# Branch and output projections of a two-layer encoder trunk, from float32 to three float32r passes

## The chip, the cores and the metric

The kernel runs on one core of one Trainium2 chip. The metric is the device time of one execution in microseconds, of the slowest (here the only) core. Trace times are microseconds from the first instruction. TensorE is called PE in the rows, VectorE DVE, ScalarE ACT, GpSimd POOL and SyncE SP.

## The reference

Two layers, each a token-mixer sub-layer and an expert sub-layer, on x of 512 tokens x 1024 channels in float32. What matters here is the end of the mixer and what follows it:

```python
gates = jax.nn.sigmoid(gate_cols + b_gate).reshape(bsz, seq, N_BRANCH, D_MODEL)
y = gates[:, :, 0] * (branches[0] @ w_branch[0])      # branches: 512 x 512 each
for i in range(1, N_BRANCH):
    y = y + gates[:, :, i] * (branches[i] @ w_branch[i])
return y @ w_out                                       # 1024 x 1024
...
x = x + g1 * mix
h = rmsnorm(x, norm2_g[l]) * (1.0 + sc2) + sh2
x = x + g2 * peer_ffn(h, ...)
```

The three branches are sliding-window attention (swa), latent attention (mla) and forgetting attention (fox). The rest of the layer (input projection, attentions, expert retrieval) is not changed.

## The kernel before

All activations lie transposed, 128 channels on the partitions by 512 tokens. Each layer runs through phases: ada, norm1, shared, swa, mla, fox, gates, w_out, norm2, experts. Every engine but SyncE waits at the start of a phase (`enter`) until TensorE, VectorE, ScalarE and GpSimd have all left the one before (`leave`, a drain and one count on a common semaphore). SyncE streams the weights through six slots `W` of 128x1024 float32 (one tile, 512 KB, each); it loads a slot again when `tile_used` says that TensorE is through with the tile in it, and it starts on a phase's tiles only when the last tiles that held its slots are used.

**Two ways to multiply.** `project` (L721) uses float32 operands as they are; the trace shows two PE instructions for each product. `product3` (L709) uses float32r operands split in a high part (rounded) and a low part (the rest) and adds three products: high x high, high x low, low x high. The mixer's input projections and the expert products already use `product3`. In the mixer GpSimd makes the parts of the weights: `split_tile` waits for the tile, rounds it (L1469) and subtracts (L1472) into `W_low`.

**fox** (`pairs`, `attention`, `prepare`, `install`). Four pairs of heads. A pair has 8 units; for each, TensorE makes scores, VectorE a maximum (L1759), ScalarE the exponential (L1219), VectorE a reciprocal (L1769) and a scale from SBUF to SBUF (L1772), TensorE turns the result (L858), ScalarE copies it (L1228), TensorE makes the output (L872). Beside the units of a pair TensorE makes the three projections of the next one. After the units VectorE installs the next pair's operands with six SBUF-to-SBUF copies (L1722, L1726, L1727; L1725 in the first pair only) and the values (L1743); TensorE's scores of the next pair wait for the install. The last pair's output is copied by L1791.

**gates** (L985, L1298, L1869). Four steps of six products g: three branches i = g % 3 for each of two output tiles e = g // 3. A weight tile holds two g, so a step has three tiles (slots 1 to 3). TensorE makes g (4 products of 128x128 by 128x512) into one of two banks, once the g before the last is gated. ScalarE makes the sigmoid of g (L1307) from gate inputs that SyncE loads back from DRAM (L640, two loads of 768 KB a step, each ahead of a weight tile in SyncE's order). VectorE multiplies (L1882, from the bank) and adds (L1886, L1888 into `mixT`). Each step begins with a small VectorE copy of the biases (L1873), for which ScalarE waits.

**w_out** (L999). Two steps of four tiles (slots 1 to 4), eight products each from `mixT`; VectorE scales and adds into xT (L1897).

**norm2** (`stream_norm`, `stream_rms`). ScalarE squares the eight tiles of xT (L1150), TensorE sums them over the partitions with a matrix of ones (L753), ScalarE makes a logarithm (L1152) and an exponential (L1153), each behind a table load, then VectorE scales xT (L1619) and the parts h_hi and h_lo are made for the experts.

Of the kernel before, what the change touches and what calls it, by code (L numbers as in the profile page):

```python
# [43 lines left out]
ds = bass.ds  # L44
# [169 lines left out]
def build_trunk(nc, x_t, stream, vecs, consts, c_t, gate_tiles, z_dram, tab_u, tab_v, u_rows, v_rows, out_t, route_dram, act_dram, layers=LAYERS):  # L214
# [3 lines left out]
    with ctx:  # L218
# [52 lines left out]
        lnv = carve(2 * T, [2, T])  # L271
        qn = carve(2 * T, [2, T])
        rope = carve(2 * T, [2, T])
        q_cur = carve(2 * T, [2, T])
        k_cur = carve(2 * T, [2, T])
        v_cur = carve(T, [TT, 128])
# [61 lines left out]
        with ExitStack() as rounded_memory:  # L338

            def again(name, shape):  # L340
                return rounded_memory.enter_context(nc.sbuf_tensor(name, shape, F32R))

            hL = again("hL", [128, KT, T])
            mix_high = again("mix_high", [128, KT * T])
            arena_high = again("arena_high", [128, ARENA])
            again("hH_place", [128, KT, T])
            gate_low = again("gate_low", [128, STEP_GATES, 1024])
# [5 lines left out]
        query_high = arena_high[:, 9 * T:11 * T]  # L353
        h_lo = sb("h_lo", [128, KT, T], F32R)
# [44 lines left out]
        tile_high = signal("tile_high", {"shared": 7, "swa": 1, "fox": 3})  # L399
        tile_split = signal("tile_split", {"shared": 7, "swa": 1, "fox": 3})  # L400
# [129 lines left out]
        def split_high(stage, n):  # L530
            return query_high if stage == "swa" or (stage, n) == ("shared", 6) else high(n % 3)
# [174 lines left out]
        def _(pe):  # L706
# [49 lines left out]
            def stream_norm(stage, layer):  # L756
                enter(pe, stage, layer)
                if stage == "norm2":
                    for k in range(KT):
                        sum_squares(stage, layer, k)  # L760
                leave(pe)
# [189 lines left out]
            with pe.Fori(0, layers) as layer:  # L951
# [33 lines left out]
                if "gates" in stages:  # L985
                    enter(pe, "gates", layer)
                    with pe.Fori(0, 4) as step:
                        for g in range(6):
                            i = g % 3
# [4 lines left out]
                            last = project(PS[2 + g % 2][:], wb[:, (g % 2) * 512:(g % 2) * 512 + 512], oT[i], kts=4)  # L994
                            last.then_inc((branch_ready if g % 2 == 0 else tile_used).sem, 1)
                    leave(pe)
                if "w_out" in stages:
                    enter(pe, "w_out", layer)
                    with pe.Fori(0, 2) as step:  # L999
                        for n in range(4):  # L1000
                            w = load_wait("w_out", layer, step, n)
                            pe.wait_ge(mixed.sem, earlier(mixed, "w_out", layer, step, n, 4))
                            project(PS[n][:], w, mixT).then_inc(tile_used.sem, 1)
                    leave(pe)
# [136 lines left out]
        def _(act):  # L1141
# [3 lines left out]
            def stream_rms(stage, layer):  # L1145
                chain.begin(stage, layer, 0)
                for k in range(KT):
                    if k >= 2:
                        act.wait_ge(square_sums.sem, square_sums.at(stage, layer, 0, k - 1))
                    fn(sq[:, k % 2, :], xT[:, k, :], ACT.Square).then_inc(squares.sem, 1)  # L1150
                act.wait_ge(square_sums.sem, square_sums.at(stage, layer, 0, KT))
                chain.link(fn(lnv[:, 0, :], NS[:], ACT.Ln, bias=cst("eps"), scale=1.0 / D))  # L1152
                fn(rstd[:, 0, :], lnv[:, 0, :], ACT.Exp, scale=-0.5).then_inc(stream_rstd.sem, 1)  # L1153
                chain.end()

            def stream_norm(stage, layer):
                enter(act, stage, layer)
                if stage == "norm2":
                    stream_rms(stage, layer)
# [109 lines left out]
            with act.Fori(0, layers) as layer:  # L1269
# [28 lines left out]
                if "gates" in stages:  # L1298
                    enter(act, "gates", layer)
                    with act.Fori(0, 4) as step:  # L1300
                        act.wait_ge(bias_copied.sem, bias_copied.at("gates", layer, step, 1))
                        for g in range(6):
# [4 lines left out]
                            fn(sig[:, g % 2, :], z_in[:, g, :], ACT.Sigmoid, bias=gate_b[:, g:g + 1]).then_inc(gate_open.sem, 1)  # L1307
                    leave(act)
                if "w_out" in stages:
                    enter(act, "w_out", layer)  # L1310
                    leave(act)
# [142 lines left out]
        def _(pool):  # L1454
# [4 lines left out]
            with pool.Fori(0, layers) as layer:  # L1459
                for stage in stages:  # L1460
# [72 lines left out]
                    if stage == "fox":  # L1533
                        with pool.Fori(1, PAIRS) as step:
                            for n in range(3):
                                split_tile("fox", step, n)
                    if stage == "experts":
# [49 lines left out]
        def _(dve):  # L1587
# [228 lines left out]
            with dve.Fori(0, layers) as layer:  # L1816
# [52 lines left out]
                if "gates" in stages:  # L1869
                    enter(dve, "gates", layer)  # L1870
                    with dve.Fori(0, 4) as step:
                        chain.begin("gates", layer, step)
                        nc.vector.tensor_copy(gate_b[:, 0:6], V[:, ds(VEC["b_gate"][0] + step * 6, 6)]  # L1873
                                              ).then_inc(bias_copied.sem, 1)
                        for g in range(6):
# [11 lines left out]
                            if i == 2:  # L1887
                                chain.link(tt(y, gated[:, g % 2, :], gated[:, (g - 1) % 2, :], ALU.add))  # L1888
                        chain.end()
# [422 lines left out]
```

## Time and profile before

| | us |
|---|---|
| median of 3 runs | 4165.5 |
| lowest and highest run | 4164.78, 4168.49 |
| span of the profiled execution | 4160.5 |
| gates, layer 1, first to last product | 674.4 to 757.1 |
| w_out, layer 1 | 761.0 to 817.9 |
| gates, layer 2 | 2740.1 to 2822.8 |
| w_out, layer 2 | 2826.8 to 2885.1 |

The times of the runs are device times; the profiled execution has its span, from the first to the last instruction, and no separate device time. In a row of the timeline stand the start, the duration, engine, line, instruction, what it writes and reads, how many instructions are merged, and in brackets how long the engine was idle before it and what released it. A matmul's duration includes its way through the array, so the distance between starts, not the duration, is what one costs in a row of them.

### The profile page before, as it was taken

What the parts mean: (1) busy time and instruction counts of PE and PEld (TensorE: products, weight loads), DVE (VectorE), ACT (ScalarE), POOL (GpSimd) and SP (SyncE); (2) the same over time, 40 slices, a digit from 0 to 9 for tenths busy, and PEclk for the clock granted to TensorE, in tenths of its full rate; (3) what the DMA queues carried; (4) which work ended last, traced back from release to release, by engine and by line L of the source; (5) the groups of instructions that cost most, each with busy time, mean ns of one, the idle gap of its engine ahead of it and who ended that gap; (6) DMA issues with size and microseconds to landing.
All of it is one profiled execution on the core that took longest, in us unless ns stands there. A gap on an engine that the chain in (4) does not pass through costs nothing.

```text
span 4160.5 us, 61961 instructions
## 1 busy us (share of the span) xinstructions
PE 3785.2 (91%) x18366; PEld 3081.0 (74%) x18366; DVE 2706.0 (65%) x5116; ACT 1504.7 (36%) x2412; POOL 1562.3 (38%) x1068
## 2 busy tenths in 40 slices
PE   4788889889999999999948788897999999999998
PEld 3555665389999998888835456653999999988887
DVE  4553333157899868888755543432479998688886
ACT  3224343133444443333333343431334444433332
POOL 2342220045876662222123323200458767522220
PEclk8898999999999999999979999998999999999999
DMA  4341112234779899999634311121447899999995
GB/s 179 127 151 48 58 53 96 78 119 145 252 270 390 344 388 370 356 351 351 242 138 152 127 53 63 60 97 61 138 149 255 298 371 368 383 360 355 355 354 213
DMA packets 340965, 906.71 MB, mean 218 GB/s; under 512 B 28704, under 2 KB 160032, under 8 KB 337312
## 3 DMA queue, kind: packets, MB, share of 16 engines
q1 hardware_dynamic: 215824, 495.33, 33.8%
q0 software_dynamic: 84480, 306.22, 19.9%
q10 hardware_dynamic: 40464, 102.78, 6.3%
q8 instruction: 94, 1.54, 0.1%
q14 instruction: 103, 0.84, 0.1%
HBM read 788.87 MB, written 115.34 MB: 217 GB/s over the span
## 4 chain that ended last, share of the span: by engine, by line
PE 64%; DVE 17%; issue 10%; POOL 3%; ACT 2%; DMA 2%; POOLq 1%; DVEq 1%; ACTq 0%; SPq 0%; PEldq 0%
PE bank L712 16%; PE bank L714 16%; PE bank L713 16%; PE bank L723 8%; DVE arena L2047 3%; PE bank L872 2%; PE bank L843 2%; DVE gathered_rows L1956 2%; DVE arena L2053 2%; DVE arena L1996 1%; POOL u_lo L1543 1%; PE bank L786 1%; DMA W<-stream 1%; PE banks4and L858 1%; DVE arena L1993 1%
## 5 line engine op out<-in xcount | busy, mean ns | idle before, releaser
L1543 POOL TENSOR_TENSOR u_lo<-W,u_hi 128x1024 fp32r<-128x1024 f32 x272 | 688.8, 2534 | 828.4 <-ACT u_hi L1322 825.9
L712 PE MATMUL bank<-h_hi,u_hi 128*128 128x384 f32 (+1 forms) x2176 | 758.8, 349 | 47.3 <-POOL u_lo L1543 47.3
L713 PE MATMUL bank<-h_lo,u_hi 128*128 128x384 f32 (+1 forms) x2176 | 739.6, 340 | 0.0
L714 PE MATMUL bank<-h_hi,u_lo 128*128 128x384 f32 (+1 forms) x2176 | 739.5, 340 | 0.0
L712 PE MATMUL bank<-u_hi,a_hi 128*128 128x512 f32 x1536 | 600.1, 391 | 5.6 <-issue 5.6
L713 PE MATMUL bank<-u_lo,a_hi 128*128 128x512 f32 x1536 | 599.6, 390 | 0.0
L714 PE MATMUL bank<-u_hi,a_lo 128*128 128x512 f32 x1536 | 599.4, 390 | 0.0
L1405 ACT ACTIVATE u_hi<-W 128x1024 fp32r<-128x1024 f32 x256 | 271.7, 1061 | 653.6 <-PE bank L714 635.2
L712 PEld LDWEIGHTS bank<-h_hi,u_hi 128*128 128x128 f32 x2176 | 412.6, 190 | 58.5 <-issue 36.8
L2093 DVE TENSOR_TENSOR u_lo<-W,u_hi 128x1024 fp32r<-128x1024 f32 x256 | 313.7, 1225 | 167.5 <-ACT u_hi L1405 167.4
L713 PEld LDWEIGHTS bank<-h_lo,u_hi 128*128 128x128 f32 x2176 | 412.6, 190 | 5.4
L714 PEld LDWEIGHTS bank<-h_hi,u_lo 128*128 128x128 f32 x2176 | 411.6, 189 | 5.3
L1551 POOL DMA_INDIRECT gathered_rows<-v_rows,arena x192 | 182.9, 952 | 559.2 <-DVE banks4and L2072 537.0
L712 PE MATMUL bank<-hH,mix_high 128*128 128x512 f32 x672 | 297.5, 443 | 82.3 <-POOLq L521 42.1
L1322 ACT ACTIVATE u_hi<-W 128x1024 fp32r<-128x1024 f32 x272 | 287.8, 1060 | 171.3 <-ACT act_out L1336 151.3
L712 PEld LDWEIGHTS bank<-u_hi,a_hi 128*128 128x128 f32 x1536 | 289.4, 188 | 66.4 <-issue 6.2
L713 PEld LDWEIGHTS bank<-u_lo,a_hi 128*128 128x128 f32 x1536 | 289.5, 188 | 60.2
L714 PEld LDWEIGHTS bank<-u_hi,a_lo 128*128 128x128 f32 x1536 | 289.4, 188 | 60.2
L713 PE MATMUL bank<-hL,mix_high 128*128 128x512 f32 x672 | 274.7, 409 | 0.0
L1956 DVE SCALAR_TENSOR_TENSOR gathered_rows<-gathered_rows,banks4and 128x1024 f32<-128x1024 f32 x192 | 231.0, 1216 | 32.2 <-DMA gathered_rows<-u_rows,arena 32.1
L1336 ACT ACTIVATE act_out<-bank 128x384 f32<-128x384 f32 x256 | 125.5, 490 | 343.9 <-PE bank L714 293.4
L2072 DVE SCALAR_TENSOR_TENSOR banks4and<-gathered_rows,arena,banks4and 128x1024 f32<-128x1024 f32 x192 | 246.2, 1282 | 0.0
(209 smaller groups left out, 6346.7 us busy)
## 6 DMA issues: line engine op xcount, KB each, us to landing
W<-tab_u SPq DMA_DIRECT2D x256, 512.0 KB, 4.1
W<-tab_v SPq DMA_DIRECT2D x256, 512.0 KB, 8.5
W<-stream SPq DMA_DIRECT2D x206, 512.0 KB, 4.9
act_scratch<-act_out ACTq DMA_DIRECT2D x256, 192.0 KB, 4.3
route_scratch<-arena ACTq DMA_DIRECT2D x24, 2048.0 KB, 11.8
act_in<-act_scratch SPq DMA_DIRECT2D x64, 768.0 KB, 6.8
g_cur<-route_scratch SPq DMA_DIRECT2D x64, 768.0 KB, 10.8
gate_raw<-gate_tiles POOLq DMA_DIRECT2D x48, 512.0 KB, 3.8
```

The source lines that it names most:

```text
L712: mm(out, w[0], a[0], start=first, stop=False)
L713: mm(out, w[0], a[1], start=False, stop=False)
L714: return mm(out, w[1], a[0], start=False, stop=last)
L723: last = mm(out, w[:, k * pitch + off:k * pitch + off + width], act[:, k, :], start=(k == 0), stop=(k == kts - 1))
L1322: fn(u_parts[0][:, u_buffer(stage, n), :], raw, ACT.Copy).then_inc(col_hi.sem, 1)
L1336: fn(act_out[:, n % 2, :], PS[6 + n % 2][:, 0:DENSE], ACT.Gelu).then_inc(col_read.sem, 1)
L1405: fn(u_parts[0][:, j % 4, :], raw, ACT.Copy).then_inc(col_hi.sem, 1)
L1543: nc.gpsimd.tensor_tensor(u_parts[1][:, b, :], raw, u_parts[0][:, b, :].bitcast(F32), ALU.subtract).then_inc(col_lo.sem, 1)
L1551: nc.gpsimd.indirect_dma_start(gather_slot(k), None, u_rows if k < SPARSE else v_rows, bass.IndirectOffsetOnAxis(ap=row[:, k % SPARSE:k % ...
L1956: stt(gather_slot(k), gather_slot(k), 1.0, pair[:], ALU.mult, ALU.mult, accum_out=dots[:, k:k + 1]).then_inc(row_used.sem, 1)
L2072: stt(pair[:], gather_slot(j), weight[:, ds(step * 8 + j, 1)], pair[:], ALU.mult, ALU.add).then_inc(row_used.sem, 1)
L2093: tt(u_parts[1][:, j % 4, :], raw, u_parts[0][:, j % 4, :].bitcast(F32), ALU.subtract).then_inc(v_lo_done.sem, 1)
```

## The change

In gates and w_out the products become `product3`. Their operands are split as follows, and w_out takes in the squares and sums of norm2.

- The weights of gates and w_out are split by GpSimd's `split_tile`; the high parts go to four rows where hH was. Gates step 0 is split in fox, gates steps 1 to 3 and w_out step 0 in gates, w_out step 1 in w_out.
- The outputs of swa and mla are split by GpSimd in fox, with two instructions of 128x2048 each, once fox's last weight tile is used; the low part replaces the output.
- The output of fox is split at the start of gates: ScalarE copies, VectorE subtracts, 4 of each, 128x512.
- The sums (mixT) are split in gates: ScalarE copies each after the sigmoid of g = 4 or 5, VectorE subtracts both at the end of the step.
- w_out is unrolled; ScalarE squares tile k of xT when it is final, TensorE sums it after the products of tile k + 1, and the logarithm and exponential are made before w_out is left.

```diff
+        branch_low = [arena_high[:, 4 * i * T:4 * (i + 1) * T]... for i in range(3)]
+        branch_high = [hL[:, 0:4, :], hL[:, 4:8, :], arena_high[:, V_CUR_AT:V_CUR_AT + 4 * T]...]
+        mixed_high = arena_high[:, QN_AT:QN_AT + KT * T]...
+        mixed_low = mix_high[:]...
...
         def split_high(stage, n):
+            if stage in ("gates", "w_out"):
+                return hH_rows[:, n * 1024:(n + 1) * 1024]
...
 # TensorE, gates
+                    pe.wait_ge(branches_split, layer * 2 + 2)
...
                             pe.wait_ge(branch_gated.sem, earlier(branch_gated, "gates", layer, step, g, 2))
                             if g % 2 == 0:
-                                wb = load_wait("gates", layer, step, g // 2)
-                            last = project(PS[2 + g % 2][:], wb[...], oT[i], kts=4)
+                                pe.wait_ge(tile_split.sem, tile_split.at("gates", layer, step, n + 1))
+                            if i == 2:
+                                pe.wait_ge(fox_split, layer * 4 + 4)
+                            hi, low = split_high("gates", n), W_low[:, TILES["gates"][1][n], :]
+                            for k in range(4):
+                                c = slice((g % 2) * 512 + k * 128, (g % 2) * 512 + (k + 1) * 128)
+                                last = product3(PS[2 + g % 2][:], [hi[:, c], low[:, c]],
+                                                [branch_high[i][:, k, :], branch_low[i][:, k, :]], k == 0, k == 3)
 # TensorE, w_out
-                            project(PS[n][:], w, mixT).then_inc(tile_used.sem, 1)
+                    pe.wait_ge(sum_split.sem, sum_split.at("gates", layer, 3, 2))
+                    for m in range(KT):
+                        step, n = m // 4, m % 4
+                        pe.wait_ge(tile_split.sem, tile_split.at("w_out", layer, step, n + 1))
...
+                        for k in range(KT):
+                            last = product3(PS[n][:], [hi[:, c], low[:, c]],
+                                            [mixed_high[:, k, :], mixed_low[:, k, :]], k == 0, k == KT - 1)
+                        last.then_inc(tile_used.sem, 1)
+                        if m >= 1:
+                            sum_squares("norm2", layer, m - 1)
+                    sum_squares("norm2", layer, KT - 1)
 # ScalarE, gates, and stream_rms("norm2") now called in w_out
+                    for k in range(4):
+                        fn(branch_high[2][:, k, :], oT[2][:, k, :], ACT.Copy).then_inc(fox_high, 1)
...
+                            if g >= 4:
+                                e = g - 4
+                                act.wait_ge(sum_ready.sem, sum_ready.at("gates", layer, step, e + 1))
+                                fn(mixed_high[e], mixT[e], ACT.Copy).then_inc(sum_high.sem, 1)
...
 # GpSimd, fox, then gates and w_out
+                        pool.wait_ge(tile_used.sem, tile_used.at("fox", layer, PAIRS - 1, 3))
+                        for i in range(2):
+                            nc.gpsimd.tensor_copy(branch_high[i], oT[i]).then_inc(branches_high, 1)
+                            pool.wait_ge(branches_high, layer * 2 + (i + 1))
+                            nc.gpsimd.tensor_tensor(branch_low[i], oT[i], branch_high[i]..., ALU.subtract)
+                        for n in range(3):
+                            split_tile("gates", 0, n)
+                    if stage == "gates":
+                        with pool.Fori(1, 4) as step:
+                            for n in range(3):
+                                split_tile("gates", step, n)
+                        for n in range(4):
+                            split_tile("w_out", 0, n)
+                    if stage == "w_out":
+                        for n in range(4):
+                            split_tile("w_out", 1, n)
 # VectorE, gates
+                    for k in range(4):
+                        dve.wait_ge(fox_high, layer * 4 + (k + 1))
+                        tt(branch_low[2][:, k, :], oT[2][:, k, :], branch_high[2][:, k, :]..., ALU.subtract)
...
+                        split_sum(0)
+                        split_sum(1)
```

## Rows read from the trace of the kernel before

**Rows 1.** The page: busy time and share of the span by engine.
```profile
PE 3785.2 (91%) x18366; PEld 3081.0 (74%) x18366; DVE 2706.0 (65%) x5116; ACT 1504.7 (36%) x2412; POOL 1562.3 (38%) x1068
```
**Rows 2.** Windows: length, busy PE, PEld, DVE, ACT, POOL, clock, DMA, GB/s.
```profile
674.40:757.10 82.70, 82.66 (x192) 36.44 (x192) 26.77 (x42) 22.01 (x28) 0.00 (x0) 1.00 0.33 114
761.00:818.00 57.00, 56.89 (x128) 24.86 (x128) 5.26 (x7) 0.00 (x0) 0.00 (x0) 0.97 0.18 59
```
**Rows 3.** Timeline of TensorE: w_out's products in layers 1 and 2.
```profile
761.00 56.89 PE L723 MATMUL bank<-mixT,W 128*128 128x512 f32 x128 [3.93 <-DMA W<-stream]
...
2826.81 58.24 PE L723 MATMUL bank<-mixT,W 128*128 128x512 f32 x128 [4.02 <-DMA W<-stream]
```
**Rows 4.** Timeline of TensorE: first and last of 21 passes, fox's last tile.
```profile
640.76 0.39 PE L712 MATMUL bank<-hH,mix_high 128*128 128x512 f32 x1
...
645.31 0.39 PE L714 MATMUL bank<-hH,W_low 128*128 128x512 f32 x1
```
**Rows 5.** Groups of GpSimd: busy us, mean ns, idle before.
```profile
L1472 POOL TENSOR_TENSOR W_low<-W,mix_high 128x1024 fp32r<-128x1024 f32 x36 | 85.8, 2384 | 6.7 <-POOL mix_high L1469 6.7
...
L1469 POOL CAST mix_high<-W 128x1024 fp32r<-128x1024 f32 x36 | 38.2, 1062 | 168.7 <-DMA W<-stream 144.6 <-POOLq L521 8.8 <-PE bank L714 8.5
```
**Rows 6.** Timeline of VectorE and GpSimd in fox, at two places.
```profile
543.24 1.27 POOL L1469 CAST mix_high<-W 128x1024 fp32r<-128x1024 f32 x1 [3.81 <-DMA W<-stream]
543.63 1.17 DVE L1722 TENSOR_SCALAR arena<-C 40x512 f32<-40x512 f32 x1
544.69 2.34 POOL L1472 TENSOR_TENSOR W_low<-W,mix_high 128x1024 fp32r<-128x1024 f32 x1 [0.18 <-POOL mix_high L1469]
544.72 2.60 DVE L1725 COPY arena<-C 40x512 f32<-40x512 f32 x1
...
579.91 2.34 POOL L1472 TENSOR_TENSOR W_low<-W,mix_high 128x1024 fp32r<-128x1024 f32 x1 [0.18 <-POOL mix_high L1469]
...
580.78 1.69 DVE L1772 TENSOR_SCALAR arena<-arena 128x384 f32<-128x384 f32 x1
```
**Rows 7.** Timeline of VectorE from fox's last weight tile to its end.
```profile
647.37 0.29 DVE L1772 TENSOR_SCALAR arena<-arena 128x128 f32<-128x128 f32 x1
...
653.48 0.49 DVE L1722 TENSOR_SCALAR arena<-C 40x512 f32<-40x512 f32 x1
...
655.59 0.42 DVE L1727 COPY arena<-arena 64x512 f32<-64x512 f32 x1
...
673.01 0.69 DVE L1791 COPY arena<-bank 128x512 f32<-128x512 f32 x1 [2.66 <-PE bank L872]
```
**Rows 8.** Timeline of VectorE across the end of a gates step.
```profile
695.31 0.69 DVE L1882 TENSOR_TENSOR arena<-arena,bank 128x512 f32<-128x512 f32 x1 [2.02 <-PE bank L723]
696.16 0.69 DVE L1888 TENSOR_TENSOR mixT<-arena 128x512 f32 x1 [0.17 <-DVE arena L1882]
697.30 0.17 DVE L1873 COPY arena<-V 128x6 f32 x1 [0.45 <-DVE mixT L1888]
700.00 0.69 DVE L1882 TENSOR_TENSOR arena<-arena,bank 128x512 f32<-128x512 f32 x1 [2.53 <-ACT arena L1307]
```
**Rows 9.** SyncE's load of a second tile; issues in gates, KB, us to landing.
```profile
690.65 0.33 SPq L649 DMA_DIRECT2D W<-stream  x1
...
W<-stream SPq DMA_DIRECT2D x13, 512.0 KB, 4.8
```
**Rows 10.** Timeline of TensorE: the first instructions after two waits.
```profile
178.60 0.50 PE L712 MATMUL bank<-hH,arena_high 128*128 128x512 f32 x1 [1.92 <-POOL W_low L1472]
...
314.21 3.53 PE L723 MATMUL bank<-arena,W 128*128 128x512 f32 x4 [3.50 <-DVE arena L1646]
```
**Rows 11.** Timeline of ScalarE, then VectorE, in norm2.
```profile
819.07 1.15 ACT L1150 ACTIVATE arena<-xT 128x512 f32<-128x512 f32 x2 [67.39 <-DVEq L521]
...
825.47 0.63 ACT L1150 ACTIVATE arena<-xT 128x512 f32<-128x512 f32 x1 [0.23 <-PE bank L753]
...
830.07 5.39 DVE L1619 SCALAR_TENSOR_TENSOR hT<-xT,gain,arena 128x512 f32<-128x512 f32 x8 [10.64 <-ACT arena L1153]
```

More of the change, by code:

```diff
@@ L271, in build_trunk @@
         lnv = carve(2 * T, [2, T])
+        QN_AT = at[0]
         qn = carve(2 * T, [2, T])
@@ L353, in build_trunk @@
         query_high = arena_high[:, 9 * T:11 * T]
+        branch_low = [arena_high[:, 4 * i * T:4 * (i + 1) * T].rearrange("p (a t) -> p a t", t=T) for i in range(3)]
+        branch_high = [hL[:, 0:4, :], hL[:, 4:8, :],
+                       arena_high[:, V_CUR_AT:V_CUR_AT + 4 * T].rearrange("p (a t) -> p a t", t=T)]
+        mixed_high = arena_high[:, QN_AT:QN_AT + KT * T].rearrange("p (a t) -> p a t", t=T)
+        mixed_low = mix_high[:].rearrange("p (a t) -> p a t", t=T)
         h_lo = sb("h_lo", [128, KT, T], F32R)
@@ L397, in build_trunk @@
         tile_used = signal("tile_used", {n: len(k) for n, (_, k) in TILES.items() if n not in EXPERT_STAGES}, credit=8)
-        tile_high = signal("tile_high", {"shared": 7, "swa": 1, "fox": 3})
-        tile_split = signal("tile_split", {"shared": 7, "swa": 1, "fox": 3})
+        tile_high = signal("tile_high", {"shared": 7, "swa": 1, "fox": 3, "gates": 3, "w_out": 4})
+        tile_split = signal("tile_split", {"shared": 7, "swa": 1, "fox": 3, "gates": 3, "w_out": 4})
+        branches_high = sem("branches_high")
+        branches_split = sem("branches_split")
+        fox_high = sem("fox_high")
+        fox_split = sem("fox_split")
+        sum_ready = signal("sum_ready", {"gates": 2})
+        sum_high = signal("sum_high", {"gates": 2})
+        sum_split = signal("sum_split", {"gates": 2})
         gate_high = signal("gate_high", {"swa": STEP_GATES, "mla": STEP_GATES})
@@ L757, in stream_norm @@
                 enter(pe, stage, layer)
-                if stage == "norm2":
-                    for k in range(KT):
-                        sum_squares(stage, layer, k)
                 leave(pe)
@@ L998, in _ @@
                     enter(pe, "w_out", layer)
[L999 to L1002, printed above, removed]
-                            project(PS[n][:], w, mixT).then_inc(tile_used.sem, 1)
+                    pe.wait_ge(sum_split.sem, sum_split.at("gates", layer, 3, 2))
+                    pe.sem_inc(held, 1)
+                    for m in range(KT):
+                        step, n = m // 4, m % 4
+                        pe.wait_ge(tile_split.sem, tile_split.at("w_out", layer, step, n + 1))
+                        pe.wait_ge(mixed.sem, earlier(mixed, "w_out", layer, step, n, 4))
+                        hi, low = split_high("w_out", n), W_low[:, TILES["w_out"][1][n], :]
+                        for k in range(KT):
+                            c = slice(k * 128, (k + 1) * 128)
+                            last = product3(PS[n][:], [hi[:, c], low[:, c]],
[4 more added lines that the diff above has]
+                    sum_squares("norm2", layer, KT - 1)
                     leave(pe)
@@ L1147, in stream_rms @@
                 for k in range(KT):
+                    if stage == "norm2":
+                        act.wait_ge(mixed.sem, mixed.at("w_out", layer, k // 4, k % 4 + 1))
                     if k >= 2:
@@ L1310, in _ @@
                     enter(act, "w_out", layer)
+                    stream_rms("norm2", layer)
                     leave(act)
@@ L1870, in _ @@
                     enter(dve, "gates", layer)
+                    for k in range(4):
+                        dve.wait_ge(fox_high, layer * 4 + (k + 1))
+                        dve.sem_inc(held, 1)
+                        tt(branch_low[2][:, k, :], oT[2][:, k, :], branch_high[2][:, k, :].bitcast(F32), ALU.subtract
+                           ).then_inc(fox_split, 1)
                     with dve.Fori(0, 4) as step:
@@ L1874, in _, with split_sum @@
                                               ).then_inc(bias_copied.sem, 1)
+                        def split_sum(e):
+                            dve.wait_ge(sum_high.sem, sum_high.at("gates", layer, step, e + 1))
+                            two = [m[:, ds(2 * step + e, 1), :].rearrange("p a t -> p (a t)")
+                                   for m in (mixed_low, mixT, mixed_high)]
+                            tt(two[0], two[1], two[2].bitcast(F32), ALU.subtract).then_inc(sum_split.sem, 1)
                         for g in range(6):
```

18 lines of the change are left out of this document (13 added, 5 removed).

## The prediction

> **What bounds the kernel now.** The page's busy times come first: TensorE is busy in 91% of the span [rows 1], so time is to be sought on it and in what it waits for. The windows of the stages changed show two kinds of stretch. The gates stage is TensorE alone: 82.66 us busy in 82.70, while VectorE is busy 26.8, ScalarE 22.0 and GpSimd not at all; w_out is the same with 56.89 in 57.00 [rows 2]. The float32 products are two instructions each, so w_out's 128 instructions are 64 products. They start after a wait of 3.93 us (layer 2: 4.02) for the first w_out tile [rows 3]. Between these stretches lie hand-overs in which TensorE waits; fox's last pair is a ping-pong of VectorE, ScalarE and TensorE. The change takes work from the TensorE stretches and puts GpSimd work on three such hand-overs. All numbers are for layer 1 unless said; layer 2 repeats them.
>
> **Products.** A float32 product costs 82.66/96 = 0.861 us in gates. A float32r pass at the full clock costs (645.31 - 640.76)/20 = 0.2275 us: the first and the last of 21 passes in a row [rows 4]. Three are 0.683 us, 21% less. Gates: 96 x 0.683 = 65.5 instead of 82.7, at most 17.2 gained. w_out: 64 x 0.683 = 43.7. The Trainium skill ("FP8 and Floating Point Precision", TensorE Precision Notes) counts true fp32 as four passes; by that three passes would save a quarter, 20.7 us in gates instead of 17.2, and some 6 us a layer over both stages more than here. The rows decide, and I keep theirs.
>
> **GpSimd's splits and the port.** A tile's split is a rounding copy, 1.06 us, and a subtraction, 2.38 us [rows 5], with 0.18 us between: 3.6 us. What matters more is what VectorE does meanwhile. In fox, a tensor_scalar of 128x512 that began at 543.63 under GpSimd's copy (543.24 to 544.51) took 1.17 us instead of the 0.49 of the same instruction at 653.48 [rows 7]; the next copy, begun at 544.72, took 2.60 us instead of 0.42 and ended 0.29 us after GpSimd's subtraction, which had gone in between the two (544.69 to 547.03). The scale of the probabilities at 580.78 ended at 582.47, 0.22 us after the subtraction of 579.91 [rows 6]. So a VectorE instruction from SBUF to SBUF is held until the running GpSimd instruction ends, and then gets about one turn per GpSimd instruction; those that read a PSUM bank are not held. The Trainium skill ("GPSIMD Engine Reference", Key points) says that GpSimd shares its SBUF interfaces with VectorE and contends with 2-port modes and two-SBUF-input instructions. The trace agrees, and this rule speaks against the change.
>
> **Fox's tail: +16 us.** GpSimd starts when TensorE has used fox's last tile, at 645.7 [rows 4]. Twice a copy and a subtraction of 128x2048 (by doubling rows 5, 2.05 and 4.7 us), then three tile splits: 13.9 + 10.8 = 24.7 us, to 670.4. The stage ended at 673.70 [rows 7], so by GpSimd alone it is hidden, by 3 us. But VectorE has four scales (from 647.37) and six install copies (653.48 to 656.01, 0.49 or 0.42 each) to do in that stretch [rows 7], and TensorE's last pair can't start before them. One turn per GpSimd instruction: scale 4 at 647.8; scale 5 waits for the first subtraction, 652.8; scale 6, 655.1; scale 7 waits for the second subtraction, 660.0; then one install copy behind each of the six small instructions (1.04 or 2.35 us each plus the turn): 661.4, 664.0, 665.3, 667.9, 669.2, 671.9. The installs are done 15.9 us late, with GpSimd through. The rest of the pair (17.7 us) follows as before, less 0.6 for the output copy that is no longer waited for, plus about 1 us for a clock gone down. +16. Bounds: 0, if everything slips between (less than nothing is excluded, since nothing is taken out of fox); +17, if nothing does. I take the upper part, since rows 6 show exactly this order.
>
> **Gates: +3.6 us.** The four extra ScalarE copies (0.63 each, as a square of that size [rows 11]) and VectorE subtractions come ahead of the first bias copy, so the first gated product is at about 7.2 us, where TensorE wants its bank at 5.6: +1.6. At each step's end the old order is: product 0.69, sum 0.69 from +0.9, bias copy at +2.0, and the next gated product 2.70 us after that [rows 8]. The two split_sum subtractions (0.69 each; the second waits for ScalarE's copy of the second sum) stand ahead of the bias copy, so the product comes at +6.5, its bank is free at +7.4, and TensorE has only 5.46 us of work: a stall of 1.9 us a step without GpSimd. With GpSimd: tile 1's load is issued some 2.3 us after its last use (690.65, behind the load of gate inputs) and lands 4.8 us later [rows 9], which is 2 us after the step's last product; its split starts just then, between the first and the second split_sum. The second waits for the copy, the bias copy for the subtraction: product at 9.4, TensorE at 10.2, stall 4.6 us. A wait of 1.92 us left the full clock, one of 3.50 us left instructions of 0.88 instead of 0.43 us [rows 10] for 3.5 us, the 1.2 GHz level: 1.7 us more. So 16.4 + 1.6 for the first step and 3 x (16.4 + 4.6 + 1.7) = 86.3 against 82.7: +3.6. Bounds: -9.5 without the port (73.2), +10 if GpSimd's copy is ahead of the first split_sum too. The tile loads themselves (4.8 + 3.6 us against two tiles' 10.9 us) hold.
>
> **Gates to w_out: +15.2 us.** SyncE loads w_out's tiles only when all gates tiles are used; the first lands 3.9 us later [rows 3]. GpSimd splits all four of step 0 before it leaves gates, and no engine enters w_out before it: 3.9 + 4 x 3.6 + 0.7 for the hand-over (673.70 to 674.40 [rows 2, 7]) = 19.1 against 3.9. Bounds +14 (3.5 a tile) and +17. The tiles of step 1 are split beside TensorE's products and cost nothing.
>
> **w_out: -4.7 us (layer 2: -6.0).** 43.7 + 7 sum products of 0.86 = 49.7, + 2.5 for a start at the lower clock (before: 56.89 - 128 x 0.429 = 2.0, and 3.3 in layer 2 [rows 3]) = 52.2 against 56.9 and 58.2. Bounds -7 and -3. **Second norm: -5.6 us.** The eight squares ran from 819.07 to 826.10 [rows 11]. One is left, 0.63; the logarithm and exponential with their table loads stay (to 830.07); the hand-over now comes behind them, +0.8. The sums just cost TensorE 6.0 inside w_out, so this edit by itself gives nothing. Bounds -4.5 and -6.
>
> **Sum.** 16 + 3.6 + 15.2 - 4.7 - 5.6 = 24.5, layer 2 with -6.0: 23.2. Together +47.7 on the profiled span of 4160.5: 4208. The median of the runs shown (4165.5) lies 5.0 above that span; no separate time of the profiled execution is given, so the 5.0 is added: 4213 us.
>
> **Rivals.** (1) Faster: VectorE slips through beside GpSimd. Place: fox's last pair and the end of each gates step. Price: fox +0 instead of +16, gates -9.5: per layer -9.5 + 15.2 - 4.7 - 5.6 = -4.6 (-5.9), 4155. It decides where fox's tail and gates together come to less than -4.9 us a layer, since the rest costs 15.2 - 4.7 - 5.6 = 4.9. For it: GpSimd's own time fits under 673.70. Against it: rows 6. 10%; something between it and no change, 4165, 7%. (2) The port holds, but VectorE's six installs go in one go: fox about +8, gates -2: 8 - 2 + 4.9 = 10.9 a layer less 1.3 once, 4186. For it: in rows 6 only two such copies in a row are seen. 18%. (3) GpSimd's copy wins each race in gates and the clock falls each step: gates +10, 4226. 15%. (4) The forecast, 50%: 4213, own range 4200 to 4222.
>
> **How the numbers follow.** What a measurement here can tell from no change is about 0.2%, 8.3 us. Range 4176 to 4231: it leaves out rival 1, what lies about no change, and little above rival 3. Faster 0.10, same 0.08, slower 0.82.
>
> **What would show it.** Right: scales and installs of 2 to 4.7 us on VectorE in fox's last pair, and the stage end at about 689 instead of 673.7; gates within 80 to 93 us with waits of 4 to 5 us at the third product of a step; GpSimd alone busy for 15 us between gates and w_out; the first row of norm2's scaling some 6.5 us after w_out's last product instead of 12.2. Wrong: VectorE durations unchanged under GpSimd's 128x2048 instructions, a fox end near 674, or a w_out that starts within 10 us.

## The result, and the profile after

The changed kernel takes 4212.3 us (median; 4211.3 to 4213.2) against 4165.5 (median of the three runs before): 1.0113 times the kernel before, 95% interval 1.0099 to 1.0126, 47 us slower. The forecast was 4213.

The page of the changed kernel: span, then busy time by engine. TensorE is busy 31 us less than in [rows 1], and the span is 48.7 us longer; so TensorE waits some 80 us more, over both layers.

```profile
span 4209.2 us, 63058 instructions
...
PE 3753.8 (89%) x18686; PEld 3159.8 (75%) x18686; DVE 2773.4 (66%) x5140; ACT 1518.5 (36%) x2436; POOL 1728.9 (41%) x1156
```

The timeline of TensorE shows where. The waits at 683.21 to 791.22 answer to the two unbroken rows of before [rows 2, 3].

```profile
638.42 0.39 PE L730 MATMUL bank<-hH,W_low 128*128 128x512 f32 x1
...
683.21 0.49 PE L728 MATMUL bank<-hL,hH_place 128*128 128x512 f32 x1 [1.64 <-DVEq L535]
...
711.37 0.76 PE L728 MATMUL bank<-arena_high,hH_place 128*128 128x512 f32 x1 [5.37 <-DVE arena L1954]
...
734.97 0.76 PE L728 MATMUL bank<-arena_high,hH_place 128*128 128x512 f32 x1 [4.52 <-POOL W_low L1513]
...
758.71 0.77 PE L728 MATMUL bank<-arena_high,hH_place 128*128 128x512 f32 x1 [4.52 <-POOL W_low L1513]
...
791.22 0.79 PE L728 MATMUL bank<-arena_high,hH_place 128*128 128x512 f32 x1 [18.65 <-POOLq L535]
...
863.65 0.77 PE L728 MATMUL bank<-h_hi,u_hi 128*128 128x512 f32 x1 [18.38 <-POOL u_lo L1603]
```

From such rows I cut each layer into five stretches: the fox tail (end of the last product with fox's last weight tile, to gates' first product), gates, the gap to w_out, w_out (first to last product of mixT), and from there to the experts' first product. Layer 1, us, sums from unrounded terms. Layer 2 differs by up to 1.1 us a stretch, in gates by up to 2.6 (x_bias, x_gap and y_gap longer, x_foxmove and y_preload shorter), and w_out before was 58.2. One float32 sum of norm2 is made after the last product of mixT, so w_out here holds six of the seven sums that were moved into it:

| | fox tail | gates | gap | w_out | norm | sum | median |
|---|---|---|---|---|---|---|---|
| before | 28.7 | 82.7 | 3.9 | 56.9 | 27.0 | 199.2 | 4165.5 |
| changed | 44.4 | 89.4 | 18.7 | 51.1 | 21.3 | 224.8 | 4212.3 |
| x_small | 37.3 | 89.1 | 18.6 | 51.2 | 21.3 | 217.4 | 4190.4 |
| x_late | 52.7 | 88.6 | 18.6 | 50.9 | 21.3 | 232.0 | 4225.5 |
| x_foxmove | 33.1 | 97.0 | 18.6 | 51.2 | 21.0 | 221.0 | 4202.6 |
| x_gwait | 44.3 | 76.7 | 18.7 | 52.2 | 21.3 | 213.2 | 4186.3 |
| x_bias | 44.5 | 71.1 | 18.6 | 52.2 | 21.0 | 207.4 | 4176.9 |
| x_gap | 44.4 | 87.1 | 7.6 | 51.4 | 21.3 | 211.9 | 4188.8 |
| x_preload | 44.4 | 87.1 | 14.7 | 60.5 | 21.3 | 228.0 | 4219.3 |
| y_preload | 43.9 | 88.9 | 3.9 | 51.6 | 21.3 | 209.7 | 4177.8 |
| x_nonorm | 44.3 | 89.0 | 18.6 | 45.8 | 28.6 | 226.3 | 4216.3 |
| y_gap | 33.1 | 73.9 | 7.7 | 51.3 | 21.0 | 186.9 | 4129.6 |
| y_best | 34.6 | 76.1 | 4.5 | 52.1 | 21.0 | 188.3 | 4130.5 |

Changed less before is 25.7 us in layer 1 and 24.4 in layer 2, 50 in all; the spans differ by 48.7. What is left is in stages that the change does not touch. They vary from one profiled run to the next: layer 1's last product with fox's last weight tile ends anywhere from 634.9 us (y_preload) to 645.7 (before). That is also why single medians differ by some us from twice a stretch.

**Fox tail.** The timeline of VectorE and GpSimd, in order of time; it answers to [rows 6, 7].

```profile
641.05 4.51 POOL L1584 TENSOR_TENSOR arena_high<-arena,hL 128x2048 fp32r<-128x2048 f32 x1 [0.18 <-POOL hL L1581]
...
642.16 3.54 DVE L1832 TENSOR_SCALAR arena<-arena 128x256 f32<-128x256 f32 x1
...
645.63 0.68 DVE L1819 TENSOR_REDUCE arena<-bank 128x1 f32<-128x512 f32 x1
...
647.63 4.50 POOL L1584 TENSOR_TENSOR arena_high<-arena,hL 128x2048 fp32r<-128x2048 f32 x1 [0.18 <-POOL hL L1581]
...
647.77 4.64 DVE L1832 TENSOR_SCALAR arena<-arena 128x512 f32<-128x512 f32 x1
652.44 1.14 DVE L1782 TENSOR_SCALAR arena<-C 40x512 f32<-40x512 f32 x1
653.60 2.50 DVE L1786 COPY arena<-arena 64x512 f32<-64x512 f32 x1
656.03 1.25 DVE L1787 COPY arena<-arena 64x512 f32<-64x512 f32 x1
...
660.88 2.34 POOL L1513 TENSOR_TENSOR W_low<-W,hH_place 128x1024 fp32r<-128x1024 f32 x1 [0.18 <-POOL hH_place L1510]
660.90 2.60 DVE L1787 COPY arena<-arena 64x512 f32<-64x512 f32 x1
```

The scale at 642.16 ends at 645.70, the subtraction beside it at 645.56; the scale at 647.77 ends at 652.41, its subtraction at 652.13. The six installs then take 1.1 to 1.3 or 2.5 to 2.6 us, in turn with GpSimd's three copies and three subtractions. The reduction from a bank at 645.63, begun while GpSimd copied, takes its usual 0.68. The Trainium skill ("GPSIMD Engine Reference", Specifications) says that contention is with 2-port perf modes and two SBUF inputs; the trace agrees in that the reduction from a bank is not held and the instructions between SBUF operands are, and it shows here for how long: to the end of GpSimd's instruction. In which mode VectorE ran them the trace does not tell.

**Gates.** The end of a step, VectorE and GpSimd, with ScalarE's table load; it answers to [rows 8].

```profile
725.05 0.69 DVE L1954 TENSOR_TENSOR arena<-arena,bank 128x512 f32<-128x512 f32 x1 [1.31 <-PE bank L730]
...
727.01 2.13 DVE L1945 TENSOR_TENSOR mix_high<-mixT,arena_high  x2 [0.42 <-DVE mixT L1960]
...
728.78 2.59 POOL L1513 TENSOR_TENSOR W_low<-W,hH_place 128x1024 fp32r<-128x1024 f32 x1 [0.18 <-POOL hH_place L1510]
...
729.07 2.33 DVE L1938 COPY arena<-V 128x6 f32 x1
731.71 1.28 ACT L1341 ACT_TABLE_LOAD   x1 [4.20 <-DVE arena L1938]
733.94 0.69 DVE L1954 TENSOR_TENSOR arena<-arena,bank 128x512 f32<-128x512 f32 x1 [2.54 <-ACT arena L1341]
```

A bias copy of six columns, 0.17 us in [rows 8], takes 2.33. ScalarE waits for it before it loads the sigmoid's table (1.28 us), the product at 733.94 needs the sigmoid, and TensorE's third product of the step (734.97) needs the bank that this product frees at 734.63. The row of TensorE names GpSimd's W_low for this wait; the tile in question was split at 731.37, so by the times it is VectorE that came last, and x_bias below confirms it. In the step that ends at 703, GpSimd's copy came ahead of the first subtraction; both subtractions were then held (4.3 us together), and TensorE's wait was the 5.37.

The windows (length, busy PE, PEld, DVE, ACT, POOL, clock, DMA, GB/s) answer to [rows 2]: gates, the stretch behind a step's wait at the 1.2 GHz level, and the gap, in which GpSimd is alone.

```profile
683.20:772.60 89.40, 74.52 (x288) 59.36 (x288) 43.60 (x52) 27.97 (x38) 32.82 (x18) 0.89 0.32 106
711.40:716.00 4.60, 4.60 (x11) 3.64 (x12) 1.23 (x2) 1.11 (x2) 0.00 (x0) 0.50 0.65 198
774.60:791.20 16.60, 0.00 (x0) 0.00 (x0) 1.31 (x2) 0.47 (x1) 13.33 (x8) 0.50 0.34 120
```

### The profile page after: what moved, and what is told of

It reads as the page before. It is cut to its first block, busy times and chain, and to the rows that moved or that the text cites. A ratio compares the mean times of both kernels' runs of the same rounds, so it can differ in the third digit from the quotient of the medians.

```text
span 4209.2 us, 63058 instructions
## 1 busy us (share of the span) xinstructions
PE 3753.8 (89%) x18686; PEld 3159.8 (75%) x18686; DVE 2773.4 (66%) x5140; ACT 1518.5 (36%) x2436; POOL 1728.9 (41%) x1156
## 4 chain that ended last, share of the span: by engine, by line
PE 60%; DVE 18%; issue 12%; POOL 3%; DMA 3%; ACT 2%; POOLq 1%; DVEq 1%; ACTq 0%; SPq 0%; PEldq 0%
PE bank L728 17%; PE bank L730 17%; PE bank L729 17%; DVE arena L2122 3%; PE bank L856 2%; PE bank L885 2%; DVE gathered_rows L2031 2%; DVE arena L2128 2%; DMA W<-stream 2%; DVE arena L2071 1%; PE bank L799 1%; POOLq L535 1%; POOL u_lo L1603 1%; DVE arena L2068 1%; PE banks4and L871 1%
```

## The experiments

All are edits of the changed kernel, and all compute everything. Ratios are to the kernel before.

**x_small**: the branch splits in pieces of 512 columns.

```diff
-  nc.gpsimd.tensor_copy(branch_high[i], oT[i])                       # and one subtraction
+  for k in range(4):
+      nc.gpsimd.tensor_copy(branch_high[i][:, k, :], oT[i][:, k, :]) # and one subtraction each
```

> GpSimd's two branch splits in fox's last pair are issued in 512-column pieces (eight copies and eight subtractions instead of two and two); all else is as in the changed kernel, whose fox tail is 44.3 us against 28.7 before. My theory (a VectorE instruction from SBUF to SBUF is held until the running GpSimd instruction ends): no scale of the probabilities is held for longer than about 1.5 us (in the changed kernel 3.54 and 4.64), the fox tail comes to about 40 us instead of 44.3, 4 us less a layer, 4204 us in all. Rival (what counts is the data that both move, or the overhead of sixteen instructions instead of four): the scales add up to the same 9 us or more and the tail stays at 44 to 46, 4212 to 4216.

4190.4 us, ratio 1.0061 (1.0044 to 1.0078). The tail is 37.3 us in both layers, 7.1 less than in the changed kernel and more than the 4 expected; the stretches account for 14.6 of the 17.7 us between the two profiled spans. The medians differ by 21.9; the rest I cannot place. VectorE and GpSimd in x_small:

```profile
641.12 1.27 POOL L1585 TENSOR_TENSOR arena_high<-arena,hL 128x512 fp32r<-128x512 f32 x1 [0.18 <-POOL hL L1582]
...
641.51 1.02 DVE L1834 TENSOR_SCALAR arena<-arena 128x256 f32<-128x256 f32 x1
...
645.42 1.32 DVE L1834 TENSOR_SCALAR arena<-arena 128x512 f32<-128x512 f32 x1
646.77 0.72 DVE L1784 TENSOR_SCALAR arena<-C 40x512 f32<-40x512 f32 x1
647.50 1.43 DVE L1788 COPY arena<-arena 64x512 f32<-64x512 f32 x1
```

The scales take 1.02 and 1.32 instead of 3.54 and 4.64, the installs 0.7 to 0.8 or 1.4 to 1.5: a turn is as long as GpSimd's instruction, not a share of the data. The same data moves in both. I had undercounted: with short pieces the installs too fall beside them (they end at 653.3, 15.2 after fox's last tile, instead of 24.7), and the pair's later scales give back 2.4 us, since GpSimd's tile splits now lie beside them.

**x_late**: GpSimd's fox work behind the pair's last output.

```diff
+  pool.wait_ge(pair_stored.sem, pair_stored.at("fox", layer, PAIRS - 1, 1))
```

> GpSimd's whole work of fox's last pair (branch splits and three tile splits, about 24 us) waits until the pair's output is stored. My theory (it is GpSimd running beside VectorE that stretches the pair): VectorE's scales and installs go back to 0.3 to 0.5 us each, the pair ends at 28.7 us less 0.7 as before, and GpSimd's 24 us stand behind it in full: tail 52 us, 8 us more a layer than the changed kernel, and a lower clock at the start of gates, 2 us: 4228 to 4233. Rival (the stretch has another cause, such as ScalarE's or TensorE's own added work): VectorE's rows stay long and the tail is 44 + 24 = 68, 4260.

4225.5 us, ratio 1.0149 (1.0132 to 1.0166); tail 52.7, as expected. The total is 2.5 us below the range named: the 2 us a layer for a lower clock did not lengthen gates (88.6 against 89.4). VectorE, then TensorE:

```profile
645.65 0.35 DVE L1834 TENSOR_SCALAR arena<-arena 128x256 f32<-128x256 f32 x1
...
649.56 0.49 DVE L1834 TENSOR_SCALAR arena<-arena 128x512 f32<-128x512 f32 x1
...
695.02 0.79 PE L728 MATMUL bank<-hL,hH_place 128*128 128x512 f32 x1 [25.45 <-POOLq L535]
```

With GpSimd idle the same VectorE instructions take 0.35 and 0.49 us. This settles the cause: the edit changes nothing of fox but the time at which GpSimd works. The alternative costs more, since 24 us then stand alone.

**x_foxmove**: the branch splits on ScalarE (copies) and VectorE (subtractions) between the pair's units; GpSimd splits tile 0 in fox, tiles 1 and 2 in gates.

```diff
 # ScalarE, units 0 to 3
+  for j in (2 * u, 2 * u + 1): fn(branch_high[j // 4][:, j % 4, :], oT[j // 4][:, j % 4, :], ACT.Copy)
 # VectorE, units 4 to 7
+  for j in (2 * u - 8, 2 * u - 7): tt(branch_low[c][:, k, :], oT[c][:, k, :], branch_high[c][:, k, :]..., ALU.subtract)
 # GpSimd, fox, then gates
-  for n in range(3): split_tile("gates", 0, n)
+  split_tile("gates", 0, 0)
+  split_tile("gates", 0, 1); split_tile("gates", 0, 2)
```

> The splits of the two branches in fox's last pair are made by ScalarE (copies) and VectorE (subtractions) beside the pair's own work, in 512-column pieces; GpSimd splits only gates' first tile there (3.5 us) and the other two in gates. My theory (the pair is stretched because each VectorE instruction waits out a GpSimd instruction, not because of the splits' amount of work): fox tail about 31 us instead of 44.3, 13 us less a layer, 4186 us. Rival (the split work is what costs, on whichever engine): the eight subtractions of 0.69 and copies of 0.6 us put 10 us on the pair's path, tail 39 or more, 4202 or more.

4202.6 us, ratio 1.0085 (1.0068 to 1.0101). The tail falls to 33.1, near the 31 of my theory, and not 39; yet the total is the rival's. Gates is 97.0 (layer 2: 95.0) instead of 89.4. VectorE, then TensorE, at gates' start:

```profile
674.40 8.01 DVE L1943 TENSOR_TENSOR arena_high<-arena,arena_high 128x512 fp32r<-128x512 f32 x4 [0.95 <-ACT arena_high L1339]
...
686.09 0.77 PE L728 MATMUL bank<-arena_high,hH_place 128*128 128x512 f32 x1 [6.00 <-DVE arena L1963]
```

In the changed kernel the four subtractions of fox's output take 2.50 us together; beside the two tile splits that I moved to this place they take 8.0, the first bias copy stands behind them, TensorE waits 6.0 and goes on at the lower clock. I had moved the same hold to another place and not costed it.

**x_gwait**: in gates steps 1 to 3, tile 1 is split only after the bias copy.

```diff
+  if n == 1: pool.wait_ge(bias_copied.sem, bias_copied.at("gates", layer, step, 1))
```

> In steps 1 to 3 of gates GpSimd starts to split tile 1 only when VectorE has copied the step's biases. My theory (the bias copy is held under GpSimd's subtraction, and so TensorE waits 4.5 to 5.4 us at the third product of a step, after which its clock falls): the bias copy takes about 0.1 instead of 2.3 us, the wait shrinks to about 2 us, the clock stays at 2.4 GHz, a step's period goes from 24 to 18.5 us, gates from 89.4 to 73, 16 us less a layer, 4180. Rival (VectorE's own added subtractions and ScalarE's copies are the cause): wait 4 us or more, within 3 us a layer of no difference, 4206 to 4218.

4186.3 us, ratio 1.0051 (1.0035 to 1.0068). The bias copy is short again and the wait 2.15 (2.19 once). The clock is up more, but not always: the granted clock of gates is 0.96 instead of 0.89, and two of the six such waits are followed by a first instruction of 0.77 or 0.69 us. VectorE, then TensorE:

```profile
707.38 0.16 DVE L1941 COPY arena<-V 128x6 f32 x1
...
711.71 0.47 PE L728 MATMUL bank<-arena_high,hH_place 128*128 128x512 f32 x1 [2.15 <-DVE arena L1957]
730.47 0.77 PE L728 MATMUL bank<-arena_high,hH_place 128*128 128x512 f32 x1 [2.15 <-DVE arena L1957]
```

Gates is 76.7 instead of 89.4: 12.6 of the 16 expected. GpSimd made the same splits; only tile 1's began 1.3 us later: 3.7 us instead of 2.5 after VectorE began the step's last product with a gate.

**x_bias**: ScalarE's gates loop written out, so that the sigmoid reads the biases in place and the bias copy goes.

```diff
-  with act.Fori(0, 4) as step: act.wait_ge(bias_copied.sem, ...)   # bias=gate_b[:, g:g + 1]
+  for step in range(4):                                            # bias=vec("b_gate")[:, 6 * step + g:...]
-  nc.vector.tensor_copy(gate_b[:, 0:6], V[:, ds(VEC["b_gate"][0] + step * 6, 6)])
```

> The bias copy of each gates step is gone: ScalarE's loop over the steps is written out and takes the biases where they lie. My theory (the chain split_sum, bias copy, sigmoid, product at each step's end is what TensorE waits for): no wait over 1 us at a step's third product, period about 17 us, gates about 69 instead of 89.4, 20 us less a layer, 4172 us. Rival (the splits of the tiles by GpSimd are late anyway): TensorE waits for tile 1's split, period 21 us or more, gates 80 or more, 4193 or more.

4176.9 us, ratio 1.0032 (1.0022 to 1.0043). Gates 71.1 (layer 2: 73.4). The waits are 1.2 to 1.9 us, not under 1 as expected. VectorE, ScalarE, then TensorE:

```profile
698.97 4.24 DVE L1942 TENSOR_TENSOR mix_high<-mixT,arena_high  x2 [0.41 <-DVE mixT L1957]
...
699.18 1.32 ACT L1340 ACTIVATE arena<-gate_raw,V 128x512 f32<-128x512 f32 x2
...
704.14 0.47 PE L728 MATMUL bank<-arena_high,hH_place 128*128 128x512 f32 x1 [1.74 <-DVE arena L1951]
...
721.91 0.47 PE L728 MATMUL bank<-arena_high,hH_place 128*128 128x512 f32 x1 [1.18 <-POOL W_low L1512]
```

The two subtractions of the sums are held as before (4.24 us), but only the product is behind them now. A wait for the tile splits alone, at the same place, is 1.2 us (721.91): so the 4.5 us that the rows of the changed kernel put down to a split were not the split's. But the edit takes two things out of this chain. In the changed kernel ScalarE loads a table (1.28 us) in each of the four steps, between the bias copy and the sigmoid; with the loop written out it loads one in the first step only. How much of the gain over x_gwait is the copy and how much the table loads was not separated.

**x_gap**: all w_out splits inside w_out (four less in gates, four more there).

> GpSimd splits all w_out tiles in the w_out stage, none before it leaves gates, so that TensorE and the others enter w_out at once. My theory (the gap between gates and w_out is the load of the first tile plus four splits of 3.5 us, only the first of which is needed): the gap goes from 18.7 to about 8 us, the other three splits lie beside products, 11 us less a layer, 4190 us. Rival (GpSimd's splits of 3.5 us a tile run late against TensorE's 5.5 us a tile, or the gap is the loads): gap 8 us, but w_out longer by as much, 4208 to 4214.

4188.8 us, ratio 1.0055 (1.0039 to 1.0072). Gap 7.6 (layer 2: 8.1), w_out 51.4: three of the four splits cost nothing beside the products. TensorE:

```profile
778.86 0.79 PE L728 MATMUL bank<-arena_high,hH_place 128*128 128x512 f32 x1 [7.65 <-POOL W_low L1513]
```

**x_preload and y_preload**: w_out's tiles in other slots, with part of step 0 split in gates.

```diff
-    "w_out": (2, ring(1, 4)),
+    "w_out": (2, [4, 5, 0, 4]),        # x_preload: three of step 0 split in gates
+    "w_out": (2, ring(4, 4)),          # y_preload: slots 4, 5, 0, 1; two of step 0 split in gates
```

> The w_out tiles get other buffers, so that three of step 0's four are loaded and split within the last step of gates, and only the fourth in w_out. My theory (the 18.7 us gap is loads and splits alone): the gap falls to 3 to 4 us as in the kernel before, about 15 us less a layer, 4183 us; GpSimd's splits beside the last step's split_sum may give back 1 to 3 us of it. Rival (the splits then hold VectorE in gates' last step for as long as they took in the gap): gates longer by 8 us or more, 4198 or more.

4219.3 us, ratio 1.0130 (1.0114 to 1.0147): both theories missed. The edit didn't do what I said. SyncE, then TensorE:

```profile
774.60 1.52 SPq L666 DMA_DIRECT2D W<-stream  x3
...
789.08 0.79 PE L729 MATMUL bank<-arena_high,hH_place 128*128 128x512 f32 x1 [14.75 <-POOLq L535]
...
822.37 0.79 PE L729 MATMUL bank<-arena_high,hH_place 128*128 128x512 f32 x1 [6.57 <-POOL W_low L1514]
```

Slot 4 held both tile 0 and tile 3, so the wait ahead of tile 0's load was for the tile just before it in the order, gates' last. The loads stayed behind gates, and the gap is 14.7 because one split of 3.5 us less stands in it. In step 1 tile 0's load had to wait for tile 3. With four slots:

> As x_preload, but with four buffers of their own for the four tiles of a w_out step: in x_preload two tiles shared one, so that SyncE's first load waited for gates' last product after all (three loads issued 0.3 us after it) and the second step's first tile came 7.4 us late. GpSimd now splits two tiles within gates' last step, two in w_out. My theory (the gap is loads and splits that stand behind the last product): the loads are issued during the last step, the gap falls from 18.7 to 4 to 7 us, w_out has no second wait, 12 us less a layer: 4188 us. Rival (the splits then hold VectorE's last subtractions for as long): gap 7.7 us as when all splits stand in w_out, or gates 4 us longer, 4191 to 4199.

4177.8 us, ratio 1.0032 (1.0020 to 1.0044), 10 us less than expected: each layer is 15 to 17 us shorter than in the changed kernel, not 12. Gap 3.9 in both layers, as long as in the kernel before; w_out has no second wait. TensorE:

```profile
771.67 0.79 PE L729 MATMUL bank<-arena_high,hH_place 128*128 128x512 f32 x1 [3.91 <-DVEq L535]
```

So the 14.7 us that the change added to the gap were splits behind late loads, and no 4 us came back in gates (88.9; layer 2: 87.1). That the gap is again 3.9 is chance: there the row named the load of the first tile [rows 3], here it names VectorE.

**x_nonorm**: the norm's squares, sums and `stream_rms` back behind w_out.

> The second norm's squares and sums are back in their own stage behind the output projection; the three-pass products stay. My theory (the sums cost TensorE inside w_out what the norm's stage saves): w_out about 6.0 us shorter, the norm's stage about 6.2 longer, 4212 us, within 3 us. Rival (the move is a gain of its own, the sums being hidden in w_out): w_out shorter by 1 us or less, norm 6 longer, 10 us slower in all, 4222.

4216.3 us, ratio 1.0124 (1.0107 to 1.0141). w_out is 5.4 us shorter, the norm's stretch 7.3 longer: 1.9 a layer, 4 in all, which agrees with the medians but is less than they can tell apart. The move of the sums is thus worth about 2 us a layer, not 5.6 and not clearly nothing. The extra 1.1 against my 6.2 lies in the sums themselves: their 16 instructions take 9.1 us where they took 7.5 before, since the clock is down for the first of them. Those 1.6 us are most of the 1.9. TensorE, ScalarE, VectorE, then the window of the first sums (length, busy PE, PEld, DVE, ACT, POOL, clock, DMA, GB/s):

```profile
837.43 9.09 PE L769 MATMUL bank<-arena,C 128*128 128x512 f32 x16 [1.86 <-ACT arena L1182]
...
836.75 1.15 ACT L1182 ACTIVATE arena<-xT 128x512 f32<-128x512 f32 x2 [63.02 <-DVEq L535]
...
849.32 1.41 DVE L1678 SCALAR_TENSOR_TENSOR hT<-xT,gain,arena 128x512 f32<-128x512 f32 x2 [12.21 <-ACT arena L1185]
...
837.40:842.00 4.60, 4.57 (x7) 1.93 (x8) 0.00 (x0) 1.76 (x3) 0.00 (x0) 0.63 0.97 352
```

**y_gap and y_best**: x_bias, x_foxmove and x_gap together; in y_best y_preload's slots take x_gap's place.

> Three of the edits together: no bias copy in gates (x_bias), the branch splits on ScalarE and VectorE (x_foxmove), the w_out splits in w_out (x_gap). My theory (three separate places; what foxmove gave back in gates' first step was the held bias copy, which is gone here): fox tail 33 us, gates 72, gap 7.7, w_out 52 against 44.4, 89.4, 18.7 and 51.1 of the changed kernel: 38 us less a layer, 4136 us, 0.7% faster than the kernel before. Rival (each place's stall is partly made up for in the next): the sum of the single gains is not reached by 15 us or more, 4151 to 4170.

> As y_gap, but with y_preload's buffers and order for w_out's tiles in place of x_gap's. My theory: the gap is 4 to 6 us instead of 7.7, some 2.5 us less a layer than y_gap, 4130 us. Rival (the two splits in gates' last step hold VectorE's last subtractions): equal to y_gap or up to 5 us slower.

y_gap: 4129.6 us, ratio 0.9917 (0.9903 to 0.9930), 35 us less than before and 83 less than the changed kernel. y_best: 4130.5 us, 0.9915 (0.9902 to 0.9929), the same as y_gap. TensorE in y_gap, three waits of layer 1 and one of layer 2, then in y_best:

```profile
685.63 0.47 PE L728 MATMUL bank<-arena_high,hH_place 128*128 128x512 f32 x1 [3.30 <-DVE arena L1959]
703.87 0.47 PE L728 MATMUL bank<-arena_high,hH_place 128*128 128x512 f32 x1 [1.64 <-DVE arena L1959]
721.59 0.47 PE L728 MATMUL bank<-arena_high,hH_place 128*128 128x512 f32 x1 [1.13 <-POOL W_low L1518]
...
2739.58 0.76 PE L728 MATMUL bank<-arena_high,hH_place 128*128 128x512 f32 x1 [3.29 <-DVE arena L1959]
...
680.85 0.77 PE L729 MATMUL bank<-arena_high,hH_place 128*128 128x512 f32 x1 [3.26 <-DVE arena L1965]
```

In layer 1 of y_gap all first instructions after waits in gates are at 0.47, and the granted clock of gates is 1.00. In layer 2 the wait of 3.29 is followed by 0.76, the granted clock is 0.96, and gates takes 76.5 instead of 73.9. By the stretches of layer 1 the gains add up to a little more than the single ones (37.9 against 17.4 + 3.8 + 13.0 = 34.2), since what x_foxmove gave back in gates' first step shrinks to a wait of 3.3.

The total of y_best (4130.5) fits its theory (4130) and its rival (equal to y_gap) alike; the rows decide. The gap is 4.5, as the theory had it. The rival's mechanism does not show: the last step of gates, which has the two extra splits, takes 11.2 us from its third product on in both kernels, and VectorE's last two subtractions take 0.69 and 0.68. What y_best loses in layer 1 stands where the clock is down: after the wait of 3.26 in gates (76.1, granted clock 0.96), and in fox's last products (granted clock 0.60 from 666.0 to 670.3, against 1.00 in y_gap), which make the tail 1.5 us longer. In layer 2, where gates has the lower clock in both (76.5 and 76.7), y_best is 1.7 us shorter than y_gap.

## Why the prediction was right

- **Fox tail**, predicted +16, measured 15.7 in both layers. The order of turns read from [rows 6] was right one by one: scale 5 was to end at 652.8, 7.1 after fox's last tile at 645.7; it is the row that starts at 642.16 and ends 6.9 after 638.8. The installs were to be through at 671.9, 26.2 after fox's last tile; they were at 663.5, 24.7 after it. Here two small errors made up for each other: the installs were through 1.5 us sooner than forecast, and from there to gates' first product it took 19.7 us, 1.3 more than before, where the forecast had 0.4 more. x_late shows the cause.
- **Gates**, predicted +3.6, measured +6.7: the mechanism was right and the size was off. The waits came as forecast: 0.44, 5.37, 4.52 and 4.52, 14.9 us in layer 1, against 1.6 + 3 x 4.6 = 15.4. The term that was mis-sized is the clock's part, 1.7 us a step from [rows 10]: the 38 passes at the lower level behind the three waits take 16.6 us, where 38 x 0.2275 would be 8.6, so 8.0 us were lost and not 5.1. (The sum was also added up 0.2 too high: 16.4 + 1.6 + 3 x 22.7 is 86.1.) x_gwait shows that the holds of the bias copy and of the subtractions ahead of it were worth 12.6 us; without the copy and the table loads behind it gates is 18.2 us shorter (x_bias; layer 2: 16.0).
- **Gates to w_out**, predicted +15.2, measured 14.7 (15.0 in layer 2). x_gap and y_preload show it as four splits in a row, of which three or four need not stand there.
- **w_out**, predicted -4.7 and -6.0, measured -5.8 and -7.3. Some 0.9 of the 1.1 is that the forecast counted seven sums and the stretch holds six. Without the sums it is 45.8 (x_nonorm), against 43.7 for full speed.
- **Second norm**, predicted -5.6, measured -5.7. "By itself gives nothing" holds to about 2 us a layer (x_nonorm), most of which is a lower clock in the sums when they stand alone.
- **Sum**, predicted 47.7 on the span, measured 48.7: by the stretches each layer came out 1.2 us above the forecast, with +3.1 in gates and -1.1 to -1.3 in w_out partly making up for each other, and stages that were not changed took 1.4 back. From the span to the median 5.0 us were added, where the changed kernel's median lies 3.1 above its span. That the forecast is within 1 us of the median is luck: single terms are off by up to 3 us a layer.

Rival 1 (VectorE slips through) fell with the first held scale. Rival 2 (the installs in one go) fell as each install got its own turn. Rival 3 was partly right: in one step in three GpSimd's copy won the race and the wait was the longer 5.4, and gates lay between it and the forecast.

## What to carry to other kernels

The faster products are worth some 11 us a layer in each stage (w_out 56.9 to 45.8 without the sums, gates 82.7 to 71.1 without the bias copy and its table loads); the making of their operands cost 15.7 + 18.2 + 14.7 = 49 in layer 1, in three hand-overs. GpSimd work beside VectorE is priced per VectorE instruction that has to take turns, not by GpSimd's busy time: make its instructions short (x_small), shift it off a critical turn (x_gwait), or take the small copy out of the chain (x_bias, where three table loads went with it); but work moved off one turn lands on another, so cost the new place too (x_foxmove). And before a helper runs ahead into the next stage, ask which piece of it the first consumer needs (x_gap), and whether the loads ahead of it can start at all, slot by slot (x_preload).

## What the runs showed of the hardware

- A VectorE copy of 128x6 is held as long as a large one: 2.33 us under a GpSimd subtraction of 2.59.
- One GpSimd subtraction of 128x2048 (4.5 us) holds one VectorE instruction for up to 4.6 us; in pieces of 128x512 (1.27 us each) no VectorE instruction beside them took more than 1.5 us (x_small).
- Waits of TensorE of 4.5 and 5.4 us in the changed kernel left its next instructions at the 1.2 GHz level (0.76 or 0.77, and a granted clock of 0.50); waits of 1.1 to 1.9 us in gates of x_bias and y_gap left 0.47. In between it is not the wait alone: 2.15 us left 0.47 or 0.77 in x_gwait, 3.3 us left 0.47 or 0.76 in y_gap, and 3.91 us left 0.79 or 0.49 in y_preload (first or second layer).
- ScalarE loads a table (1.28 us) in every gates step while its steps are a loop, and in the first step only when they are written out (x_bias, y_gap). In the changed kernel the load stands between the bias copy and the sigmoid.
